# Feed-forward norms behind the first matrix, and cumulative decays made once per layer

## The chip, the cores and the metric

The kernel runs on one core of a Trainium2 chip. The metric is the device time of one execution in microseconds (us); the median of several runs is compared. The core has TensorE (matrix products into PSUM), VectorE, ScalarE, GpSimd (POOL) and SyncE, each with its own instruction stream; they meet at semaphores. All weights and activations are float32.

## The reference, cut to what matters

One inference step of a 2-layer decoder trunk for 256 prompt tokens and 32 sample tokens (8 requests of 4), 288 columns in all. A layer is

```python
x = x + 0.5 * swiglu(rmsnorm(x, f1n), f1w13, f1w2)
mix, ... = token_mixing(rmsnorm(x, mn), ...)     # state-space branch beside attention branch
x = x + mix                                      # mix = merged @ w_o
x = x + 0.5 * swiglu(rmsnorm(x, f2n), f2w13, f2w2)
...
def rmsnorm(x, g):                               # over the 1024 features of a token
    y = xf * lax.rsqrt(jnp.mean(xf * xf, axis=-1, keepdims=True) + NORM_EPS)
    return y * g
def swiglu(x, w13, w2):
    a, b = jnp.split(x @ w13, 2, axis=-1)
    return (jax.nn.silu(a) * b) @ w2
```

The state-space branch has 8 groups of 4 heads and works in chunks of 128 tokens. For every head it needs `a_cs = cumsum(dt * a_head)` over a chunk, `decay = exp(a_cs[l] - a_cs[s])` for l >= s, and `exp(a_cs)`. Both token sets share the weights, and the outputs also hold the updated caches and states.

## The kernel before

Activations lie features-on-partitions: `x` is [128, 8 tiles, 288]. Every weight is loaded as float32 into one of two buffers, `w_raw[s]`, in units of 128x2048. ScalarE rounds it to `w_hi` (`high_unit`), VectorE or POOL computes the remainder `w_lo` (`low_unit`), and the activation is split into `u_hi` and `u_lo` in the same way. `product` (lines 1467 to 1469) makes one 128x128 by 128x288 step of three matmuls: hi by hi, hi by lo, lo by hi. So each step that this document counts is one of these matmuls, a unit is 16 products or 48 steps, and a pair is one unit in each buffer. The semaphores `raw_in`, `hi_ready`, `lo_ready` and `unit_done` pass a unit from SyncE's load to ScalarE, VectorE and TensorE, and back.

Order in a layer: norm 1, W13 (11 pairs), W2 (5 pairs and one of half width), norm 2, the input projections, convolution and attention, the state-space stage, gated norm, output projections and `w_o`, norm 3, W13 (11 pairs), W2.

A norm: `add_to_x` adds the product to `x` (4 adds), ScalarE squares `x`, TensorE sums the squares over partitions with a matrix of ones (`norm`, 8 matmuls, shown as 16 pieces in float32), ScalarE takes the root, VectorE the reciprocal and the normalized `full`, ScalarE rounds it to `u_hi`, VectorE forms `u_lo`. Only then does the first matrix start. In W13, unit 0 holds the gate columns a (PSUM banks 0 and 1) and unit 1 the value columns b (banks 2 and 3). ScalarE takes `silu` of the banks, VectorE the product `hidden` and its split.

The state-space stage, per group: VectorE multiplies a triangle by the step sizes (`a_tri`, line 1245) and spreads them (`a_exp`). TensorE makes from these the segment sums (line 1836) and the cumulative sums (lines 1842 to 1845), ScalarE takes their exponentials (`dec`, `e_off`, `e_s`). VectorE forms `xdt` and `xdte`, masks `dec` (line 1290), and TensorE makes the outputs (line 1863), turns the old states, applies them (line 1890) and makes the new states' products (line 1898), from which VectorE updates the states in place (line 1337). Between these TensorE works on the weights of the gates (`fill`, 24 products a group). At the start of a group it waits for the state updates before it turns the keys (`b_turned`).

SyncE issues all loads in one written order: states for the coming groups, then weight units. The loads of a unit wait until its buffer's remainder has been taken. At the top of the layer loop it loads the layer's vectors.

Of the kernel before, what the change touches and what calls it, by code (L numbers as in the profile page):

```python
# [17 lines left out]
F32 = mybir.dt.float32  # L18
# [51 lines left out]
W_LINE = 384  # L70

# [115 lines left out]
def trunk(nc, x_prompt, x_sample, cache_kv_w128, cache_kv_w512, cache_kv_w2048, state_conv, state_ssm,  # L187
# [9 lines left out]

    SKEWED = P * (W_LINE + 1)
# [50 lines left out]
    dt_fm = place("dt_fm", [HEADS, TP + P], at=attn_at)  # L249
    dt_raw = place("dt_raw", [P, 3, HEADS])  # L250
# [51 lines left out]
    hidden = r("hidden", [P, 2, T])  # L302
    y_out = place("y_out", [P, 2, D], at=F_AT)
# [22 lines left out]
    a_tri = [r(f"a_tri{n}", [P, HPG, P]) for n in range(2)]  # L326
    xdt = r("xdt", [P, 2, 256])
    cbm = r("cbm", [P, 2, P])
    r = Plan(R1 + 16384)
    dec = [r(f"dec{n}", [P, HPG, P]) for n in range(2)]  # L330
# [3 lines left out]
    a_exp = r("a_exp", [P, 256])  # L334
# [6 lines left out]
    four = r("four", [P, 3, 4, TS])  # L341
    cbm_s = r("cbm_s", [TS, TS])
    a_tri_s = r("a_tri_s", [TS, HPG, TS])
    dec_s = r("dec_s", [TS, HPG, TS])
    a_exp_s = r("a_exp_s", [TS, 256])
    e_s = r("e_s", [P, 2, TS + NB])
    off_s = r("off_s", [P, 2, TS])
    assert r.now <= R2, r.now - R2
# [8 lines left out]
    with ExitStack() as ctx:  # L357
# [23 lines left out]
        row_evac = sem("row_evac", ROWS, 4)  # L381

# [22 lines left out]
        to_end_ready = sem("to_end_ready", 1)  # L405

# [101 lines left out]
        def _(sp):  # L508
# [28 lines left out]
            with sp.Fori(0, DEPTH) as l:  # L537
# [87 lines left out]

                def side(n):
# [50 lines left out]
        def _(act):  # L677
# [10 lines left out]
            def norm(l, n, ready, m):  # L688
# [11 lines left out]
                for part in range(4):  # L700
                    tiles = slice(2 * part, 2 * part + 2)
                    wait(act, normed_part, l, 4 * n - 3 + part)
                    act.activation(u_hi[:, tiles], full[:, tiles], ACT.Copy).then_inc(u_hi_ready.sem, 1)

            def swiglu(l, m0, e0, n0):
                def body(i):
                    high_unit(0, l * PAIRS + (m0 + 1 + i))

                    act.wait_ge(unit_done[0].sem, l * PAIRS + (m0 + 2 + i))
                    act.wait_ge(evac[1].sem, l * EVACS + (e0 + 1 + i))  # L710
                    act.activation(silu_a[:], ps[:, 0:2, 0:T], ACT.Silu).then_inc(evac[0].sem, 1)
                    high_unit(1, l * PAIRS + (m0 + 1 + i))
                with act.Fori(0, PAIRS_W13) as i:
                    body(i)
                with act.Fori(0, PAIRS_W2 - 1) as i:
                    high(l * PAIRS + (PAIRS_W13 + m0 + 1 + i))
                high_unit(0, l * PAIRS + (m0 + PAIRS_W13 + PAIRS_W2))
# [10 lines left out]
            with act.Fori(0, DEPTH) as l:  # L728
# [3 lines left out]
                norm(l, 1, R_W2B - ROWS, m)  # L732
                swiglu(l, M_W13A, E_W13A, 0)
# [141 lines left out]
                for g in range(G):  # L875
                    wait(act, seg_product, l, g + 1)
# [1106 lines left out]
```

## Time and profile before

| | us |
|---|---|
| median of 3 runs | 2260.61 (2260.49 to 2263.87) |
| the profiled execution | 2262.05 |
| its span, first to last instruction | 2260.4 |
| TensorE busy | 2063.5 (91%) |
| VectorE busy | 1223.6 (54%) |
| ScalarE busy | 1012.9 (45%) |
| mean granted TensorE clock | 0.958 of full |

PE is TensorE, DVE VectorE, ACT ScalarE, SP SyncE. A line such as L1337 is a line of the kernel before. Matmuls are pipelined and the ends of their records are modelled, so the distance between starts tells their pace. In the chain, pieces follow one another without overlap.

### The profile page before, as it was taken

How to read it: one execution, taken by the hardware profiler on the slowest of the kernel's cores; microseconds unless marked ns; L12 is line 12 of the kernel's file. 1: busy time of each engine (PE TensorE's matmuls, PEld its weight loads, DVE VectorE, ACT ScalarE, POOL GpSimd, SP SyncE). 2: the span in 40 equal slices, each digit the busy share in tenths (PEclk: the TensorE clock that was granted, in tenths of full speed). 3: DMA queues.
4: the chain of work that ended last, by engine and by line, in shares of the span. 5: the costliest groups of instructions: out<-in, count | busy, mean ns of one | idle time of the engine just before them, and what ended most of it. 6: DMA issues, size and time to landing. Idle time of an engine off the chain costs nothing.

```text
span 2260.4 us, 38368 instructions
## 1 busy us (share of the span) xinstructions
PE 2063.5 (91%) x15028; PEld 1951.5 (86%) x15028; DVE 1223.6 (54%) x1944; ACT 1012.9 (45%) x1159; POOL 303.3 (13%) x138
## 2 busy tenths in 40 slices
PE   6999899997999896999899998998899998889996
PEld 5999898886888886999889998897788887879996
DVE  3554545775776543554355435457857757335443
ACT  3553333465445422554355434345645453245532
POOL 2000001221111364000000000021201015530000
PEclk9999998998999998999999999899899998999998
DMA  6544464432445243354435446434234442425541
GB/s 189 174 159 167 120 198 142 144 111 76 136 155 165 94 149 112 130 167 165 137 130 167 149 140 188 158 123 144 94 97 151 157 146 94 149 93 167 167 150 57
DMA packets 258375, 317.06 MB, mean 140 GB/s; under 512 B 9182, under 2 KB 232990, under 8 KB 258154
## 3 DMA queue, kind: packets, MB, share of 16 engines
q1 hardware_dynamic: 249800, 287.94, 39.7%
q0 software_dynamic: 7776, 26.73, 3.3%
q8 instruction: 76, 1.25, 0.2%
q10 hardware_dynamic: 680, 0.80, 0.1%
q14 instruction: 43, 0.35, 0.0%
HBM read 291.46 MB, written 26.33 MB: 141 GB/s over the span
## 4 chain that ended last, share of the span: by engine, by line
PE 72%; issue 11%; DVE 6%; ACT 4%; POOL 3%; DMA 1%; DVEq 1%; SPq 1%; POOLq 0%; ACTq 0%
PE ps L1467 19%; PE ps L1469 19%; PE ps L1468 19%; PE ps L1568 4%; POOL w_lo L1394 3%; ACT w_hi L686 2%; PE ps L1890 2%; DVE w_lo L960 2%; PE ps L1552 1%; PE ps L1836 1%; PE ps L1545 1%; PE ps L1898 1%; PE ps L1863 1%; PE ps L1772 1%; DMA w_raw<-in_ffn_w_dram 1%
## 5 line engine op out<-in xcount | busy, mean ns | idle before, releaser
L1467 PE MATMUL ps<-u_hi,w_hi 128*128 128x288 f32 x2736 | 833.5, 305 | 52.2 <-DVE u_lo L987 39.8
L1468 PE MATMUL ps<-u_lo,w_hi 128*128 128x288 f32 x2736 | 819.4, 299 | 0.0
L1469 PE MATMUL ps<-u_hi,w_lo 128*128 128x288 f32 x2736 | 816.4, 298 | 0.0
L686 ACT ACTIVATE w_hi<-w_raw 128x2048 fp32r<-128x2048 f32 x249 | 476.4, 1913 | 647.5 <-PE ps L1469 621.1
L960 DVE TENSOR_TENSOR w_lo<-w_raw,w_hi 128x2048 fp32r<-128x2048 f32 x196 | 449.2, 2292 | 574.0 <-ACT w_hi L686 573.9
L1467 PEld LDWEIGHTS ps<-u_hi,w_hi 128*128 128x128 f32 x2736 | 525.0, 192 | 64.5 <-issue 59.9
L1469 PEld LDWEIGHTS ps<-u_hi,w_lo 128*128 128x128 f32 x2736 | 526.9, 193 | 0.0
L1468 PEld LDWEIGHTS ps<-u_lo,w_hi 128*128 128x128 f32 x2736 | 526.4, 192 | 0.0
L1394 POOL TENSOR_TENSOR w_lo<-w_raw,w_hi 128x2048 fp32r<-128x2048 f32 x53 | 244.2, 4608 | 410.9 <-ACT w_hi L686 410.8
L1467 PE MATMUL ps<-h_hi,w_hi 128*128 (+1 forms) x704 | 208.4, 296 | 14.7 <-DVE w_lo L960 14.7
L1469 PE MATMUL ps<-h_hi,w_lo 128*128 (+1 forms) x704 | 207.4, 295 | 0.0
L1468 PE MATMUL ps<-h_lo,w_hi 128*128 (+1 forms) x704 | 207.3, 294 | 0.0
L1467 PEld LDWEIGHTS ps<-h_hi,w_hi 128*128 128x128 f32 x704 | 132.0, 188 | 17.4 <-DVE w_lo L960 11.5
L1469 PEld LDWEIGHTS ps<-h_hi,w_lo 128*128 128x128 f32 x704 | 132.0, 188 | 0.0
L1468 PEld LDWEIGHTS ps<-h_lo,w_hi 128*128 128x128 f32 x704 | 132.0, 188 | 0.0
L1431 POOL DMA_DIRECT2D out_dram<-kv_p x6 | 4.1, 681 | 848.6 <-DVE kv_s L1119 848.4
L1140 DVE SCALAR_TENSOR_TENSOR acc<-flat,conv_wt,acc 128x312 f32<-128x312 f32 x192 | 104.5, 586 | 7.3
L686 ACT ACT_TABLE_LOAD x45 | 57.7, 1283 | 73.4 <-DMA w_raw<-in_ffn_w_dram 73.3
L1467 PE MATMUL ps<-y_hi,w_hi 128*128 128x288 f32 (+1 forms) x256 | 79.0, 308 | 9.8 <-POOL w_lo L1394 9.8
L1468 PE MATMUL ps<-y_lo,w_hi 128*128 128x288 f32 (+1 forms) x256 | 77.7, 303 | 0.0
L1469 PE MATMUL ps<-y_hi,w_lo 128*128 128x288 f32 (+1 forms) x256 | 77.5, 303 | 0.0
L1890 PEld LDWEIGHTS ps<-flat,h_t 128*128 128x128 f32 x512 | 59.9, 192 | 14.7 <-ACT h_t L907 14.7
(274 smaller groups left out, 2529.1 us busy)
## 6 DMA issues: line engine op xcount, KB each, us to landing
w_raw<-in_ffn_w_dram SPq DMA_DIRECT2D x128, 1024.0 KB, 5.0
w_raw<-in_w_in_dram SPq DMA_DIRECT2D x82, 1024.0 KB, 5.6
h<-in_state_ssm_dram SPq DMA_DIRECT2D x32, 512.0 KB, 4.7
out_dram<-h POOLq DMA_DIRECT2D x32, 512.0 KB, 3.7
w_raw<-in_w_ssd_out_dram SPq DMA_DIRECT2D x16, 1024.0 KB, 4.9
kv_in<-in_cache_kv_w_dram SPq DMA_DIRECT2D x32, 256.0 KB, 4.2
w_raw<-in_w_o_dram SPq DMA_DIRECT2D x8, 1024.0 KB, 5.0
w_raw<-in_ffn_w_dram SPq DMA_DIRECT2D x8, 512.0 KB, 3.4
```

Source lines behind the costliest of these rows:

```text
L686: act.activation(w_hi[s][:], raw[s][:], ACT.Copy).then_inc(hi_ready[s].sem, 1)
L960: dve.tensor_tensor(w_lo[s][:], raw[s][:], w_hi[s][:].bitcast(F32), ALU.subtract)\
L1140: last = dve.scalar_tensor_tensor(out=dst, in0=src, scalar=tap, in1=dst, op0=ALU.mult, op1=ALU.add)
L1394: pool.tensor_tensor(w_lo[s][:], raw[s][:], w_hi[s][:].bitcast(F32), ALU.subtract)\
L1467: pe.matmul(out, wh, hi, start=first, stop=False)
L1468: pe.matmul(out, wh, lo, start=False, stop=False)
L1469: return pe.matmul(out, wl, hi, start=False, stop=last)
L1545: last = pe.matmul(ps[:, bank, 0:T], ones, src[:, k, :], start=(n == 0), stop=(n == len(tiles) - 1))
L1552: last = pe.matmul(ps[:, 0, 0:T], ones, full[:, k, :], start=(k == 0), stop=(k == KD - 1))
L1568: return pe.transpose(out, src, square[0:p, 0, 0:p])
L1772: last = pe.matmul(ps[half, 6 + n % 2, 0:P], kv_p[:, kt, g, 1, i * HD:(i + 1) * HD], pt_p[n % 2][:, g, kt, :], start=(g == 0 and kt == 0), ...
L1890: last = pe.matmul(ps[:, 3, at:at + OFF_W], h0_t[:, b, :], fc[:, TP + b * NT:TP + b * NT + OFF_W], start=True, stop=True)
```

## The change

Three things are changed, each in both layers.

*The lead.* Norms 1 and 3 no longer stand ahead of W13. `lead` splits `x` times the gain straight into `u_hi` and `u_lo`; TensorE starts W13's first pair with it, into banks 4 to 7. The squares are made meanwhile, added on VectorE from eight tiles to two, and summed by two matmuls into bank 3 after the first pair. The reciprocal root then scales what comes out of the matrix: `a_normed` and `b_normed`, one VectorE product each per pair, before `silu` and the gate. Norm 2 stays as it was.

*The tail.* The last unit of W2 and of `w_o` runs bank by bank, and the adds to `x` follow every two banks. W2's half-width pair is split at half width, and the first half of the following unit is split before the adds.

*The cumulative decays.* Cumulative sums of all heads are made once a layer by five small matmuls after the step sizes, copied to `sums_fm` and `sums_tm`, stored to DRAM by a transfer on ScalarE's queue and loaded back group by group, spread over partitions, by four transfers on SyncE's queue (`decay_sums`). VectorE forms the differences, at most zero, straight in `dec`.

```diff
 SyncE
+def decay_sums(g):
+    if g:
+        wait(sp, seg_ready, l, g)
+    else:
+        wait(sp, sums_out, l, 16)
+        wait(sp, o_s_copied, l, 1)
+    heads = slice(HPG * g, HPG * g + HPG)
+    sp.dma_start(sums[:]..., decay_dram[heads, 0:TP].unsqueeze(0).broadcast_to((P, HPG, TP)))
+    sp.dma_start(sums_s[:], decay_dram[heads, TP:].unsqueeze(0).broadcast_to((TS, HPG, TS + NB)))
+    for j in range(2):
+        sp.dma_start(e_sums[g % 2][64 * j:64 * j + 64], decay_dram[heads, P:]...)
...
+decay_sums(0)
 for n in range(4):
     side(n)
...
 for t in range(3):
     states(t)
+decay_sums(1)
 for g in range(G):
+    if g + 2 < G:
+        decay_sums(g + 2)
     for t in range(2 * g + 3, min(2 * g + 5, KI)):
         states(t)
 ScalarE
+def lead(l, n, ready, gain, m):
+    for o in range(4):
+        wait(act, row_evac, l, ready + o + 1)
+        for k in (2 * o, 2 * o + 1):
+            last = act.activation(u_hi[:, k, :], x[:, k, :], ACT.Copy, scale=vecs[:, gain + k:gain + k + 1])
+        last.then_inc(u_raw_hi.sem, 1)
+    high_unit(1, m)
+    for o in range(4):
+        act.activation(full[:, 2 * o:2 * o + 2, :], x[:, 2 * o:2 * o + 2, :], ACT.Square)
+    high_unit(0, m + 1)
+    act.activation(warm[:], eps[:], ACT.Sqrt)
+    wait(act, sum_ready, l, n)
+    act.activation(rms[:], ps[:, SUM_BANK, 0:T], ACT.Sqrt, bias=eps[:], scale=1.0 / D)
...
+    wait(act, vec_ready, l, 1)
-    norm(l, 1, R_W2B - ROWS, m)
+    lead(l, 1, R_W2B - ROWS, V_F1, m)
...
-    last = act.activation(dec[c][:], ps[:, 4 + c, :].rearrange("p (h c) -> p h c", h=HPG), ACT.Exp)
+    last = act.activation(dec[c][:], dec[c][:], ACT.Exp)
+    act.activation(sums_fm[:], ps[0:HEADS, 7, 0:CS_W], ACT.Copy).then_inc(sums_ready.sem, 1)
...
+    act.dma_start(decay_dram, sums_fm[:]).then_inc(sums_out.sem, 16)
 VectorE
+def lead(l, n, gain, m):
+    for o in range(4):
+        wait(dve, u_raw_hi, l, 4 * (n // 2) + o + 1)
+        for k in (2 * o, 2 * o + 1):
+            last = dve.scalar_tensor_tensor(out=u_lo[:, k, :], in0=x[:, k, :], scalar=vecs[:, gain + k:gain + k + 1],
+                                            in1=u_hi[:, k, :].bitcast(F32), op0=ALU.mult, op1=ALU.subtract)
+        last.then_inc(u_ready.sem, 1)
+    low_unit(1, m)
+    wait(dve, squared, l, 4 * n)
+    dve.tensor_tensor(full[:, 0:4, :], full[:, 0:4, :], full[:, 4:8, :], ALU.add)
+    dve.tensor_tensor(full[:, 0:2, :], full[:, 0:2, :], full[:, 2:4, :], ALU.add)
+    low_unit(0, m + 1)
+    wait(dve, rms_ready, l, n)
+    dve.reciprocal(rinv[:], rms[:])
+def gate(i, bank):
+    dve.wait_ge(unit_done[0].sem, l * PAIRS + (m0 + 2 + i))
+    dve.tensor_tensor(a_normed[:], ps[:, bank:bank + 2, 0:T], rinv_2, ALU.mult).then_inc(a_ready.sem, 1)
+def value(i, bank):
+    dve.wait_ge(unit_done[1].sem, l * PAIRS + (m0 + 2 + i))
+    dve.tensor_tensor(b_normed[:], ps[:, bank:bank + 2, 0:T], rinv_2, ALU.mult).then_inc(b_taken.sem, 1)
+    dve.wait_ge(silu_ready.sem, ...)
+    dve.tensor_tensor(hidden[:], silu_a[:], b_normed[:], ALU.mult)
+    split(hi, lo, hidden[:]).then_inc(h_ready.sem, 1)
+with dve.Fori(1, PAIRS_W13) as i:
+    gate(i, 0)
+    low_unit(0, l * PAIRS + (m0 + 1 + i))
+    value(i, 2)
+    low_unit(1, l * PAIRS + (m0 + 1 + i))
...
+wait(dve, early_hi, l, n0 // PAIRS_W13 + 1)
+dve.tensor_tensor(w_lo[0][:, D:], raw[0][:, D:], w_hi[0][:, D:].bitcast(F32), ALU.subtract)
+def add_to_x(l, m_end, n0, factor, following=None):
+    for o in range(4):
+        if following is not None and o == 2:
+            dve.wait_ge(hi_ready[0].sem, following + 1)
+            dve.tensor_tensor(w_lo[0][:, 0:D], raw[0][:, 0:D], w_hi[0][:, 0:D].bitcast(F32), ALU.subtract)
+        if o < 3:
+            wait(dve, banks_done, l, n0 + o + 1)
+        else:
+            wait(dve, unit_done[1], l, m_end)
+        dve.scalar_tensor_tensor(out=x[:, 2 * o:2 * o + 2, :], in0=ps[:, 2 * o:2 * o + 2, 0:T], ...)
...
-    dve.tensor_scalar(a_tri[c][:, h, :], tri, da[:, c, HPG * g + h:HPG * g + h + 1], None, ALU.mult)
+    dve.tensor_scalar(dec[c][:, h, :], sums[:, h, c, :], sums_tm[:, c, HPG * g + h:HPG * g + h + 1], 0.0,
+                      ALU.subtract, ALU.min)
+low_unit(0, m + M_W13B)
-add_to_x(l, M_WO + PAIRS_WO, 1.0)
-norm(l, 3, V_F2)
+add_to_x(l, M_WO + PAIRS_WO, B_WO, 1.0)
+lead(l, 3, V_F2, m + M_W13B)
 POOL
-with pool.Fori(PAIRS_SIDE, PAIRS_SIDE + PAIRS_G + PAIRS_SO + PAIRS_AO + PAIRS_WO) as i:
+with pool.Fori(PAIRS_SIDE, PAIRS_SIDE + PAIRS_G + PAIRS_SO + PAIRS_AO + PAIRS_WO - 1) as i:
 TensorE
+wait(pe, row_evac, l, ready + 3)
+panel_unit(0, l * PAIRS + m0, (l, n), 4)
+panel_unit(1, l * PAIRS + m0, None, 4)
+wait(pe, squares_added, l, n // 2 + 1)
+for k in range(2):
+    last = pe.matmul(ps[:, SUM_BANK, 0:T], ones, full[:, k, :], start=(k == 0), stop=(k == 1))
+panel_unit(0, l * PAIRS + (m0 + 1))
+wait(pe, rms_ready, l, n)
+panel_unit(1, l * PAIRS + (m0 + 1))
+with pe.Fori(2, PAIRS_W13) as i:
+    for s in range(2):
+        taken = b_taken if s else a_ready
+        pe.wait_ge(taken.sem, l * taken.per + (h - PAIRS_W13 + i))
+        panel_unit(s, l * PAIRS + (m0 + i))
...
+for c in range(2):
+    pe.matmul(ps[0:HEADS, 7, c * P:(c + 1) * P], da[:, c, :], tri, start=True, stop=True)
+pe.matmul(ps[0:HEADS, 7, TP:CS_W], da[0:TS, 2, :], tri_sel_s, start=True, stop=True)
+pe.matmul(ps[:, 4, 256:320], tri, da[:, 0:2, :].rearrange("p c h -> p (c h)"), start=True, stop=True)
+pe.matmul(ps[0:TS, 4, 320:352], tri_s, da[0:TS, 2, :], start=True, stop=True)
...
-    last = pe.matmul(ps[:, 4 + c, :], sgt, a_tri[c][:].rearrange("p h c -> p (h c)"), start=True, stop=True)
-    pe.matmul(ps[:, 6, t * P:(t + 1) * P], a_exp[:, t * P:(t + 1) * P], tri, start=True, stop=True)
-    pe.matmul(ps[:, 6, 256 + t * 40:256 + (t + 1) * 40], a_exp_s[:, t * P:(t + 1) * P], tri_sel_s, ...)
-    pe.matmul(ps[0:TS, 6, 336:464], sgt_s, a_tri_s[:].rearrange("p h c -> p (h c)"), start=True, stop=True)
```

## Rows read from the trace of the kernel before

**Rows 1.** The page: busy us, share, instructions; the chain by engine.
```profile
PE 2063.5 (91%) x15028; PEld 1951.5 (86%) x15028; DVE 1223.6 (54%) x1944; ACT 1012.9 (45%) x1159; POOL 303.3 (13%) x138
...
PE 72%; issue 11%; DVE 6%; ACT 4%; POOL 3%; DMA 1%; DVEq 1%; SPq 1%; POOLq 0%; ACTq 0%
```

**Rows 2.** Busy time by stage: state-space; projection to second feed-forward; between layers.
```profile
core 0: us, PE busy (x) PEld busy (x) DVE busy (x) ACT busy (x) POOL busy (x), PEclk, DMA share, GB/s
...
541.70:747.00 205.30, 197.50 (x1612) 175.17 (x1611) 141.24 (x442) 97.36 (x163) 18.23 (x22) 1.00 0.43 141
...
892.00:907.20 15.20, 4.36 (x18) 2.96 (x16) 11.37 (x11) 7.83 (x10) 4.86 (x2) 0.86 0.26 82
...
1125.20:1145.40 20.20, 9.75 (x33) 7.64 (x31) 12.93 (x20) 11.46 (x15) 0.00 (x0) 0.75 0.25 80
```

**Rows 3.** The chain in one group: start us, us, what.
```profile
644.05 1.72 PE ps L1836 x4
...
647.42 0.48 PE ps L1568 x3
...
651.08 0.43 PE ps L1856 x2
...
665.71 1.07 PE ps L1898 x16
...
670.41 1.72 PE ps L1836 x4
```

**Rows 4.** VectorE in order of time, same group's end: start, us, what.
```profile
666.85 4.22 DVE L1337 SCALAR_TENSOR_TENSOR h<-h,e_s,ps 128x128 f32<-128x128 f32 x16
...
671.28 0.42 DVE L1268 TENSOR_TENSOR xdt<-ps,dt 128x256 f32<-128x256 f32 x1 [0.20 <-issue]
...
676.14 0.27 DVE L1293 TENSOR_TENSOR dec_s<-dec_s,cbm_s 32x128 f32<-32x128 f32 x1
```

**Rows 5.** ScalarE in order of time, the first half of that group.
```profile
642.65 0.41 ACT L866 ACTIVATE silu_z<-ps 128x288 f32<-128x288 f32 x1 [5.32 <-PE ps L1469]
...
648.32 0.59 ACT L891 ACTIVATE b_diag<-ps,pick 128x128 f32<-128x128 f32 x2
```

**Rows 6.** VectorE in order of time, at the turn from W13 to W2.
```profile
184.34 2.29 DVE L960 TENSOR_TENSOR w_lo<-w_raw,w_hi 128x2048 fp32r<-128x2048 f32 x1 [4.17 <-ACT w_hi L686]
186.97 0.75 DVE L1010 TENSOR_TENSOR hidden<-silu_a,ps 128x576 f32<-128x576 f32 x1 [0.34 <-issue]
```

**Rows 7.** The page's transfers: xcount, KB each, us to landing.
```profile
h<-in_state_ssm_dram SPq DMA_DIRECT2D x32, 512.0 KB, 4.7
```

**Rows 8.** VectorE and TensorE in order of time, projection to second feed-forward.
```profile
892.25 2.75 DVE L1022 SCALAR_TENSOR_TENSOR x<-ps,x 128x576 f32<-128x576 f32 x4 [22.59 <-PE ps L1469]
...
900.54 5.90 DVE L995 SCALAR_TENSOR_TENSOR full<-x,vecs,rinv 128x288 f32<-128x288 f32 x4
...
893.78 4.15 PE L1552 MATMUL ps<-full,square 128*128 128x288 f32 x16 [1.56 <-ACT full L693]
907.25 0.58 PE L1467 MATMUL ps<-u_hi,w_hi 128*128 128x288 f32 x1 [9.32 <-DVE u_lo L987]
```

**Rows 9.** Busy time, two microseconds after that start (columns as rows 2).
```profile
911.00:913.00 2.00, 2.00 (x10) 2.00 (x9) 0.00 (x1) 0.51 (x1) 0.00 (x0) 0.50 0.00 0
```

**Rows 10.** TensorE in order of time, the first W2's tail, second half.
```profile
253.29 0.40 PE L1467 MATMUL ps<-h_hi,w_hi 128*128 128x288 f32 x1 [1.20 <-DVE w_lo L960]
```

**Rows 11.** ScalarE and TensorE in order of time, between the layers.
```profile
1124.47 1.91 ACT L686 ACTIVATE w_hi<-w_raw 128x2048 fp32r<-128x2048 f32 x1 [4.91 <-DMA w_raw<-in_ffn_w_dram]
1128.46 1.28 ACT L693 ACT_TABLE_LOAD   x1 [2.08 <-issue]
1129.75 2.40 ACT L693 ACTIVATE full<-x 128x576 f32<-128x576 f32 x4
...
1142.35 0.58 PE L1467 MATMUL ps<-u_hi,w_hi 128*128 128x288 f32 x1 [5.33 <-DVE u_lo L987]
```

**Rows 12.** VectorE and TensorE in order of time, at the start.
```profile
28.34 0.53 DVE L1039 TENSOR_TENSOR lines<-ps,line_mask 4x384 f32<-4x384 f32 x1
...
39.17 0.58 PE L1467 MATMUL ps<-u_hi,w_hi 128*128 128x288 f32 x1 [5.32 <-DVE u_lo L987]
```

More of the change, by code:

```diff
@@ L325, in trunk @@
     h0_t = r("h0_t", [P, NB, P])
-    a_tri = [r(f"a_tri{n}", [P, HPG, P]) for n in range(2)]
-    xdt = r("xdt", [P, 2, 256])
-    cbm = r("cbm", [P, 2, P])
+    sums = r("sums", [P, HPG, 2, P])
+    e_sums = [r(f"e_sums{n}", [P, 2, E_W]) for n in range(2)]
+    sums_s = r("sums_s", [TS, HPG, TS + NB])
+    r = Plan(R1 + 33024)
+    dec = [r(f"dec{n}", [P, HPG, P]) for n in range(2)]
+    four = r("four", [P, 3, 4, TS])
+    dec_s = r("dec_s", [TS, HPG, TS])
+    assert r.now <= R2
     r = Plan(R1 + 16384)
-    dec = [r(f"dec{n}", [P, HPG, P]) for n in range(2)]
     b_tm = r("b_tm", [P, 2, NS])
@@ L707, in body, with swiglu, silu @@
+            def swiglu(l, m0, n0):
+                def silu(i):
+                    act.wait_ge(a_ready.sem, l * a_ready.per + (n0 + 1 + i))
+                    act.activation(silu_a[:], a_normed[:], ACT.Silu).then_inc(silu_ready.sem, 1)
+                high_unit(1, l * PAIRS + (m0 + 1))
+                silu(0)
+                with act.Fori(1, PAIRS_W13) as i:
                     high_unit(0, l * PAIRS + (m0 + 1 + i))
-                    act.wait_ge(unit_done[0].sem, l * PAIRS + (m0 + 2 + i))
@@ L940, in _ @@
                 high_unit(0, m + M_W13B)
-                norm(l, 3, R_WO, m + M_W13B)
-                swiglu(l, M_W13B, E_W13B, PAIRS_W13)
+                lead(l, 3, R_WO, V_F2, m + M_W13B)
+                swiglu(l, M_W13B, PAIRS_W13)
             wait(act, row_evac, DEPTH, 0)
@@ L1473, in u_part, with panel_unit @@
                 pe.wait_ge(u_ready.sem, u_ready.at(l, 4 * n - 3 + part))
-            def panel_unit(s, m, norm=None):
+            def panel_unit(s, m, norm=None, bank=0):
                 pe.wait_ge(lo_ready[s].sem, m + 2)
@@ L1482, in panel_unit, with panels @@
                             u_part(*norm, k // 2)
-                        last = product(ps[:, 2 * s + o, 0:T], s, k * 256 + o * P, u_hi[:, k, :], u_lo[:, k, :],
+                        last = product(ps[:, bank + 2 * s + o, 0:T], s, k * 256 + o * P, u_hi[:, k, :], u_lo[:, k, :],
                                        k == 0, k == KD - 1)
                 last.then_inc(unit_done[s].sem, 1)
-            def panels(l, m0, e0, n, norm=None):
+            def panels(l, m0, e0, n):
                 settle(pe)
@@ L1506, in row_unit, with end_by_bank, tail_by_bank, step @@
                 end.then_inc(unit_done[s].sem, 1)
+            def end_by_bank(s, k0, hi, lo):
+                for o in range(KD):
+                    for k in range(2):
+                        last = product(ps[:, o, 0:T], s, k * D + o * P, hi[:, k0 + k, :], lo[:, k0 + k, :], False, k == 1)
+                    if o % 2:
+                        last.then_inc(unit_done[s].sem if o == KD - 1 else banks_done.sem, 1)
+            def tail_by_bank(m, k0, hi, lo):
+                def step(s, o):
+                    return product(ps[:, o, 0:T], s, o * P, hi[:, k0 + s, :], lo[:, k0 + s, :], False, s == 1)
+                pe.wait_ge(lo_ready[0].sem, m + 2)
+                for o in range(KD):
+                    last = step(0, o)
+                last.then_inc(unit_done[0].sem, 1)
+                pe.wait_ge(lo_ready[1].sem, m + 2)
+                for o in range(KD):
+                    last = step(1, o)
+                    if o % 2:
+                        last.then_inc(unit_done[1].sem if o == KD - 1 else banks_done.sem, 1)
             def rows(l, m0, n, hi, lo, ready, tail=0, low_banks=None):
```

230 lines of the change are left out of this document (134 added, 96 removed).

## The prediction

> **What bounds the kernel now.** I read four views in this order. The page says that TensorE is busy for 2063.5 us of a span of 2260.4, and that 72% of the chain that ended last is its own [rows 1]. So time goes only where TensorE does less work or stands still less. The table of busy time by stage says where it stands still [rows 2]: it fills 197.5 of the 205.3 us of the state-space stage, but 4.36 of the 15.2 us between the mixer's last projection and the second feed-forward, and 9.75 of the 20.2 us between the layers. These two holes hold norms, and their mean granted clock (0.86 and 0.75) is below full. The third view is the chain inside one group of heads: TensorE goes from piece to piece without a wait, so the group is paced by its work [rows 3]. The fourth is the order of time on VectorE and ScalarE in the same groups [rows 4, 5], because what they need becomes the limit when TensorE needs less.
>
> Units used below. A 128x288 product step costs 0.133 us: the 24 between 647.90 (647.42 + 0.48) and 651.08 take 3.18 us [rows 3]. A weight unit is 48 steps, 6.4 us. Splitting one takes VectorE 2.29 us [rows 6] and ScalarE 1.91 us [rows 11].
>
> **Part 1, the decays.** Per group TensorE loses the segment and exponent products (lines 1836 to 1845): 644.05 to 647.42, 3.37 us [rows 3]. All 16 groups would give 53.9 us if nothing else took over. Something does. After the state products (line 1898, end 665.71 + 1.07 = 666.78) VectorE updates the states from 666.85 to 671.07, forms the weighted inputs from 671.28, and ends the masked decays at 676.14 + 0.27 = 676.41 [rows 4]: a chain of 9.63 us that the change keeps. TensorE reaches the output products 7.46 us after a group's segment products begin (651.08 + 0.43 − 644.05), so at 677.87 in the group that begins at 670.41 [rows 3]. Without the 3.37 us it is there at 674.5 and must wait until 676.41. The gain is 677.87 − 676.41 = 1.46 us, less a hand-over: 1.4. ScalarE is no tighter: from the last side copy to the end of the key copies it takes 642.65 to 648.91 [rows 5], and its exponentials come no later than before. The first group of a layer has no state update before it. There VectorE's part is 671.28 to 676.41 without the gate product (some 0.7), 4.4 us, against 7.46: 3.0, and I take 2.9. A layer gains 2.9 + 7 x 1.4 = 12.7, two layers **25.4 us**.
>
> Added in its place: four loads a group on SyncE's queue (512, 20 and 2 x 86 KB). State loads of 512 KB land after 4.7 us [rows 7]. Each group's loads are issued once the group before it has used the buffer, in the middle of a group, and are wanted in the middle of the next, some 24 us later. State and weight loads queued behind them wait for the group's end anyway. I cost them at nothing; without that cover each group would pay a landing, 5 us. Five small products of the step sizes per layer: no row shows them; between nothing and five of the segment pieces at 0.43 us (1.72 / 4 [rows 3]) I take 1 us a layer: **−2 us**. ScalarE's three copies and one store lie in idle time; without it, 2 us.
>
> **Part 2, the lead of the second feed-forward.** Now the adds start at 892.25, when the projection ends; 16 column-sum pieces run from 893.78 to 897.93; four of the normalized products take 5.90 us; the first product starts at 907.25 [rows 8]. After the change the adds follow the banks, 12 steps (1.6 us) apart. VectorE splits W13's unit 0 first: its buffer is free when the last unit starts (892.2 − 6.4 = 885.8), ScalarE's half ends at 887.7, VectorE's at 890.0. The adds of 0.69 us (2.75 / 4) catch up, and the last ends at 892.95. Then come eight low products; no row shows them. The like ones with two tensor inputs take 5.90 / 4 = 1.48 us at worst, and half an add, 0.34, is the best; I take 0.47, nearest to the add. The first pair is ready at 893.95, so the first product starts 13.3 us earlier. Before, the first 24 steps ran at half clock (10 started in 2 us [rows 9], some 0.24 us each): 2.6 us, which a rest of 1.8 us should not cost, since the column sums after such a rest (893.78) took 0.26 us a piece. Back come the pace of the first pairs (0.3) and a column sum of four pieces within the stream (1.0). Net 14.6, twice: **29.2 us**. If the clock falls all the same, 5 us less; with low products at 1.48, 16 us less.
>
> **Part 3, the mix norm and the end.** Half-width tail splits remove the wait of 1.20 us before the tail's second half [rows 10], which then ends at 255.3. Adds by bank, the last two behind a half split on VectorE, end at 257.05 instead of 259.5 (256.7 + 2.75). The column sums follow TensorE and close at 259.5 instead of 262.4: 2.9, twice: **5.8 us**. The final norm waits for the adds alone: **2.4 us**.
>
> **Part 4, between the layers.** Here the weights are late: ScalarE waits for them until 1124.47 [rows 11], and SyncE's order is unchanged. VectorE now waits for ScalarE's first half (1.05 by width) with all four adds queued behind; two half splits of 1.2 and the adds end at 1130.7. Then it jumps to the loop's top (2.08 us on ScalarE [rows 11]; VectorE's jump isn't shown: 0 to 4, I take 2), copies the gains (0.5), and ScalarE loads a table (1.28 [rows 11]) that was hidden before; copy and low pair follow. First product 1136.2 against 1142.35 [rows 11]; less the column sum: **4.9 us**.
>
> The Trainium skill, ScalarE: Activation LUTs, "What ACT_TABLE_LOAD costs", adds a drain of about 1.38 us to each switch. The trace disagrees: the load at 1128.46 lasts 1.28 and the next activation begins at 1129.75. By the page this term and the next would each be 1.4 us smaller.
>
> **Part 5, the start.** VectorE's bias lines end at 28.87, so the gains are there at 29.4; table load, copy and low pair put the first product at 32.4 instead of 39.17 [rows 12]: 6.8, less the column sum, plus a faster pace of the low pairs: **6.0 us**. The weights then meet the bias table's transfer earlier; up to 2 us may go.
>
> **Part 6, the W13 loop.** VectorE gets two products with the reciprocal, each like the gate product of 0.75 us [rows 6]. From the end of unit 1 it does the value product, the gate, its split (0.75 + 0.2 + 2.3) and then the weight split: 5.6 us of TensorE's 6.4. The loop stays TensorE's, with 0.8 us to spare. At the turn to W2 that order costs: there unit 1's weights are due after 3.2 us. They are late by 1.15 now (186.65 against 185.5 [rows 6]), and by 2.45 then. Four times 1.3: **−5.2 us**.
>
> Sum: 25.4 − 2 + 29.2 + 5.8 + 2.4 + 4.9 + 6.0 − 5.2 = 66.5 us. The profiled execution took 2262.05 us, 1.65 of it outside the span; that gives 2195.5. The median of the runs stands 1.4 us below it: **2194 us**.
>
> **The rivals.** *The decays bring nothing:* the loads arrive late, or VectorE's chain grows by 1.4 us. For it: some of the loads are in pieces of 160 and 672 bytes. Against: 24 us of lead. 2194 + 25 = 2219. *TensorE stays the limit in the state-space stage* and all 53.9 us come, against [rows 4]: 2194 − 28 = 2166. *The longer value step overruns the W13 loop:* each of 40 pairs pays what exceeds the 0.8 us; 0.3 to 0.6 us over cost 12 to 24: 2206 to 2218. It decides the sign beyond 66.5 / 40 = 1.7 us a pair, that is when VectorE's 5.6 us exceed 8.1, so with value and gate products of over 2 us instead of 0.75: at 8.6 us, 2280. *A drain after each table load:* two loads are uncovered, 2 x 1.4: 2197; this is the skill's rule, and the rows show no drain. *The lead brings nothing,* TensorE waiting for the sum as before: 2194 + 40 = 2234; against it, its first products need the low pairs alone.
>
> **Numbers.** Forecast with its sizes some us off (2182 to 2206) 0.64; drain 0.06; loop overrun 0.10; decays nothing 0.10; TensorE stays the limit 0.04; lead nothing 0.02; no change 0.02; slower 0.02. The range, 2180 to 2218, holds the first three and leaves out the others. Under 0.2% (4.5 us) a difference can't be told from none. Faster 0.96, same 0.02, slower 0.02.
>
> **What would show it.** Right: groups of about 24.2 us in which TensorE waits some 2 us, for the updated states and the masked decays; the first product of the second feed-forward 2 us after the projection, at full clock; a wait of 2.4 us at each turn from W13 to W2; some 12 us of rest between the layers. Wrong: VectorE or ScalarE waiting for the decay loads, TensorE waiting inside the W13 loop, half clock after the projection, or low products far from 0.47 us.

## The result, and the profile after

The changed kernel takes 2231.93 us (median of 4 runs, 2229.12 to 2235.49) against 2261.1 (2260.49 to 2263.87): ratio 0.9869, interval 0.9852 to 0.9887. It is 29 us faster where 66 were forecast, and lies outside the range of 2180 to 2218. The profiled execution took 2232.02 us, its span 2230.3.

Three lines of the page after, the first two as in [rows 1], the third its row of TensorE's granted clock in 40 slices:

```profile
PE 2026.2 (91%) x14776; PEld 1932.7 (87%) x14776; DVE 1267.4 (57%) x2000; ACT 900.1 (40%) x1101; POOL 285.3 (13%) x134
...
PE 64%; issue 11%; DVE 9%; DMA 6%; POOL 3%; ACT 3%; DVEq 2%; SPq 1%; POOLq 0%; ACTq 0%
...
PEclk9999998998989999999999999898989999999998
```

TensorE is busy for 37 us less, although 16 times 3.37 = 54 us of its products are gone. The view of cores says where a part is: the mean granted clock is lower.

```profile
core 0: 2230.3 us, clock 0.948
```

Before it was 0.958 of 2260.4 us. What is missing from full clock adds up to 0.042 x 2260.4 = 95 us before and 0.052 x 2230.3 = 116 us after: 21 us more.

The table compares the two traces stage by stage. A stage begins at TensorE's first product or turn of it; a W2 stage begins where its first pair comes to unit 1, so that the wait at the turn falls in the stage before. "Forecast" is the sum of the prediction's terms that fall in a stage.

| stage | before, us | after, us | gain | forecast |
|---|---|---|---|---|
| start and first W13, layer 0 | 186.69 | 186.26 | 0.4 | 4.7 |
| W2, mix norm, input projections, layer 0 / 1 | 147.5 / 147.5 | 144.3 / 146.4 | 3.2 / 1.1 | 2.9 / 2.9 |
| step sizes, attention, layer 0 / 1 | 205.9 / 206.0 | 211.8 / 212.4 | -5.9 / -6.4 | -1.0 / -1.0 |
| state-space, layer 0 / 1 | 207.6 / 207.6 | 207.3 / 206.6 | 0.3 / 1.0 | 12.7 / 12.7 |
| gates to the end of the second W13, layer 0 / 1 | 307.7 / 311.0 | 294.3 / 294.4 | 13.3 / 16.6 | 13.3 / 13.3 |
| second W2, layer boundary, first W13 of layer 1 | 233.9 | 229.0 | 4.9 | 3.6 |
| second W2 of layer 1, end | 99.2 | 97.5 | 1.6 | 2.4 |

The gains add up to 30.1, the difference of the two spans. At the second feed-forward and between the layers the lead brings what was said or more; at the start it brings 0.4 us instead of 4.7. The state-space stage brings 1.3 us instead of 25.4. That is 24 of the 36 us that are missing. The attention stage is 10 more in this trace; in the control further down (after_again) it loses 0.3 and 2.2 us instead of 5.9 and 6.4, so most of that part did not come back.

Busy time by stage after (columns as [rows 2]): state-space in layers 0 and 1, and the second W13 of layer 0.

```profile
542.33:749.66 207.33, 185.35 (x1512) 171.26 (x1513) 138.56 (x428) 98.54 (x164) 19.35 (x24) 0.93 0.56 164
...
1631.75:1838.34 206.59, 184.06 (x1512) 169.51 (x1513) 138.47 (x428) 98.54 (x164) 19.37 (x24) 0.94 0.56 165
...
896.22:1044.00 147.78, 145.38 (x1085) 144.85 (x1085) 96.29 (x87) 56.23 (x43) 0.00 (x0) 1.00 0.48 158
```

Before, this stage ran at a granted clock of 1.00 [rows 2]. Now it is 0.93 and 0.94: 0.07 x 207 = 14.5 us and 0.06 x 207 = 12.4 us are missing from full clock in a stage where 12.7 were to be gained. Where the clock falls is seen on TensorE in order of time, in one pair of groups (start, us, what, and in brackets how long it had waited and for what):

```profile
592.41 0.44 PE L1737 MATMUL ps<-square,flat 128*128 128x128 f32 x2 [0.73 <-DVE h L1468]
...
596.83 0.67 PE L2015 MATMUL ps<-xdte,b_tm 128*128 128x256 f32 x2 [0.68 <-ACT b_diag L968]
...
597.75 1.09 PE L2022 MATMUL ps<-dec,xdt 128*64 128x128 f32 x16 [0.25 <-DVE dec_s L1424]
...
610.91 2.99 PE L2049 MATMUL ps<-flat,h_t 128*128 128x28 f32 x16 [2.32 <-ACT h_t L984]
...
616.26 0.44 PE L1601 MATMUL ps<-u_lo,w_hi 128*128 128x288 f32 x1
616.50 0.44 PE L1602 MATMUL ps<-u_hi,w_lo 128*128 128x288 f32 x1
...
625.94 1.09 PE L2022 MATMUL ps<-dec,xdt 128*64 128x128 f32 x16 [1.29 <-DVE dec_s L1424]
...
644.10 0.44 PE L1737 MATMUL ps<-square,flat 128*128 128x128 f32 x2 [0.73 <-DVE h L1468]
```

The short waits for updated states (0.73) and masked decays (0.25 and 1.29) are those that the prediction named. Two others are not: 0.68 us for a key copy of ScalarE's (`b_diag`), and 2.32 us for the second turned state (`h_t`). Behind the latter the next 16 pieces take 2.99 us instead of 1.97, and products follow at 0.24 us each instead of 0.133: that is the lower level, 1.2 GHz (granted clock 1.00 from 600.00 to 608.50, 0.55 from 610.90 to 618.20). A group begins with the turn of its keys, here at 590.08, 619.11 and 641.77. The first takes 29.0 us; the second has no wait for `h_t` and takes 22.7. The pair takes 51.7 us, against 51.2 before. ScalarE in order of time shows what was late:

```profile
606.60 0.68 ACT L947 ACTIVATE silu_z<-silu_z 128x576 f32<-128x576 f32 x1
...
608.03 1.91 ACT L727 ACTIVATE w_hi<-w_raw 128x2048 fp32r<-128x2048 f32 x1 [0.75 <-DMA w_raw<-in_w_in_dram]
609.85 1.01 ACT L984 ACTIVATE h_t<-ps 128x1024 f32<-128x1024 f32 x1
```

TensorE had turned the state by 607.4. ScalarE copies it at 609.85, since in its order the split of a weight unit stands ahead, and that unit was still on its way. Before, the same order cost TensorE 1.45 us in every second group, at full clock and with the unit landed in time: its split began at 660.88 without a wait. So 1.45 us are the order's alone, and the rest is the late unit's.

### The profile page after: what moved, and what is told of

It is laid out like the page before. It is cut to its first block, busy times and chain, and to the rows that moved or that the text cites. A ratio compares the mean times of both kernels' runs of the same rounds, so it can differ in the third digit from the quotient of the medians.

```text
span 2230.3 us, 37820 instructions
## 1 busy us (share of the span) xinstructions
PE 2026.2 (91%) x14776; PEld 1932.7 (87%) x14776; DVE 1267.4 (57%) x2000; ACT 900.1 (40%) x1101; POOL 285.3 (13%) x134
## 4 chain that ended last, share of the span: by engine, by line
PE 64%; issue 11%; DVE 9%; DMA 6%; POOL 3%; ACT 3%; DVEq 2%; SPq 1%; POOLq 0%; ACTq 0%
PE ps L1600 18%; PE ps L1602 17%; PE ps L1601 17%; POOL w_lo L1527 3%; PE ps L1737 3%; DMA w_raw<-in_w_in_dram 3%; PE ps L2049 2%; DVE w_lo L1037 2%; ACT w_hi L727 2%; DMA out_dram<-h 1%; DVE h L1468 1%; PE ps L2057 1%; PE ps L1700 1%; DMA w_raw<-in_ffn_w_dram 1%; PE ps L1928 1%
## 5 line engine op out<-in xcount | busy, mean ns | idle before, releaser
L727 ACT ACTIVATE w_hi<-w_raw 128x2048 fp32r<-128x2048 f32 x237 | 453.6, 1914 | 752.3 <-PE ps L1602 726.1
L1037 DVE TENSOR_TENSOR w_lo<-w_raw,w_hi 128x2048 fp32r<-128x2048 f32 x188 | 430.4, 2289 | 393.5 <-ACT w_hi L727 393.4
L1527 POOL TENSOR_TENSOR w_lo<-w_raw,w_hi 128x2048 fp32r<-128x2048 f32 x49 | 226.0, 4613 | 396.0 <-ACT w_hi L727 395.9
L2049 PEld LDWEIGHTS ps<-flat,h_t 128*128 128x128 f32 x512 | 67.3, 211 | 21.0 <-ACT h_t L984 21.0
L2049 PE MATMUL ps<-flat,h_t 128*128 128x28 f32 x512 | 68.7, 288 | 17.9 <-ACT h_t L984 17.9
L1116 DVE TENSOR_TENSOR b_normed<-ps,rinv 128x576 f32<-128x576 f32 x44 | 33.3, 757 | 84.5 <-PE ps L1602 84.5
```

The source lines that it names most:

```text
L727: act.activation(w_hi[s][:], raw[s][:], ACT.Copy).then_inc(hi_ready[s].sem, 1)
L1037: dve.tensor_tensor(w_lo[s][:], raw[s][:], w_hi[s][:].bitcast(F32), ALU.subtract)\
L1116: dve.tensor_tensor(b_normed[:], ps[:, bank:bank + 2, 0:T], rinv_2, ALU.mult)\
L1527: pool.tensor_tensor(w_lo[s][:], raw[s][:], w_hi[s][:].bitcast(F32), ALU.subtract)\
L2049: last = pe.matmul(ps[:, 3, at:at + OFF_W], h0_t[:, b, :], fc[:, TP + b * NT:TP + b * NT + OFF_W], start=True, stop=True)
```

## The experiments

**Theory A:** the waits that take the place of TensorE's removed work, above all the one for a copy that stands behind a load on ScalarE, let the granted clock fall, and half clock takes the gain back. **Theory B (rival):** the decay loads delay the weight units, and this paces the groups, whatever the clock. The later kernels were measured in three sets, each on another chip and each beside the kernel before: only_dec, only_lead, hfirst and dummy; noload, hfirst_turn, all3 and shift; lead_hfirst, zlate and after_again. The kernel before had a median of 2261 us beside the first result and of 2266 us beside each of these sets, so ratios are compared.

### One part alone: only_dec and only_lead

The kernel before with the hunks of one part of the diff.

> The kernel before with the cumulative decays alone; no lead, no tail. The prediction's Part 1: 25.4 - 2 us faster than before, 2237. Theory A (the waits that take the place of TensorE's removed work let the granted clock fall, and half clock takes the saved time back): the state-space stage stays within 2 us of 205.3 in both layers although TensorE has 3.4 us less work in each group, with 8 to 15 us of each stage at half clock where before had none; the five added products and a later cache load cost 3 to 6 us a layer ahead of it, so 2264 to 2273, slower than before. Theory B (the decay loads hold up the weight loads): also no gain, but at full clock, with ScalarE's weight split waiting for its load in every second group.

Measured: 2255.19 us, ratio 0.9941 (0.9917 to 0.9965). Faster by 11 us, not slower as A had put it: from the cached keys to the state-space stage it took 187 us in both layers, 188 in the kernel before, so the 3 us lost there in the changed kernel are not the decays' alone. The state-space stage, busy time in both layers:

```profile
541.48:743.74 202.26, 182.72 (x1512) 168.47 (x1513) 138.47 (x428) 98.32 (x164) 19.34 (x24) 0.95 0.58 168
1644.14:1843.72 199.58, 179.56 (x1513) 165.67 (x1513) 138.56 (x428) 98.35 (x164) 19.38 (x24) 0.96 0.58 171
```

Gains of 5.3 and 8.0 us with 10 and 8 us missing from full clock. The sums, 15 and 16 a layer, are above the forecast of 12.7, so not all that was missing held TensorE up.

This run also shows that the wait for `h_t` need not grow. It is 1.46 to 1.88 us here, 1.46 in five of the eight places, and the clock fell behind seven of them. What is new ahead of it are the short waits, 0.73, 0.68 and 0.26 us in the group with its keys at 589.22. Those alone (hfirst below) leave the clock at 1.00, and so did the 1.45 us alone in the kernel before.

> The kernel before with lead and tail alone; the decays stay as they were. The prediction's parts 2 to 6 give 29.2 + 5.8 + 2.4 + 4.9 + 6.0 - 5.2 = 43 us: 2218. From the two traces, stage by stage without the state-space stage and what lies just ahead of it: 2219 to 2226. If lead and decays act on each other (a different phase of the clock) the sum of both single gains differs from the 29 us of the whole change by more than 5.

Measured: 2228.91 us, ratio 0.9838 (0.9816 to 0.986): 37 us, close to the forecast of 43 for these parts. The single gains add up to 48 us; the whole change gives 29, and 41 in the control below. One cause is seen here: the old state-space code, unchanged, ran at 0.95 and 0.98 of full clock, 217.2 and 211.3 us instead of 207.6, behind waits of 1.45 us (1.73 in two places) like those that had cost no clock before:

```profile
532.24:749.47 217.23, 208.49 (x1624) 184.63 (x1625) 141.45 (x442) 98.02 (x164) 19.28 (x24) 0.95 0.41 134
1623.68:1834.95 211.27, 202.36 (x1625) 179.41 (x1625) 141.45 (x442) 98.19 (x164) 19.39 (x25) 0.98 0.41 137
```

### The copy ahead of the late weights: hfirst

```diff
 ScalarE
+                        if t and g % 2 == 0:
+                            side_high(3 * g + 1)
                         side(3 * g + 1 + t)
-                        if t == 0 and g % 2 == 0:
-                            side_high(3 * g + 1)
 VectorE, behind the masked decays
+                    if g % 2:
+                        side_low(3 * g - 2)
 VectorE, behind the next group's differences
-                    if g % 2 == 0:
-                        side_low(3 * g + 1)
```

> The changed kernel with one reordering in the state-space stage: in every even group ScalarE copies the second turned state before it splits the weight unit that is still on its way, and VectorE takes that unit's remainder in the next group, behind the masked decays. Theory A (ScalarE's copy stands in line behind a load; TensorE's wait of 2.3 us for it and the half clock behind it eat the gain): both go, groups of 23 to 24 us, 184 to 194 us for the stage, 2192 to 2206. Theory B (the weights themselves are late): TensorE then waits for weights in the fill products instead, and the time stays within 5 us of 2232.

Measured: 2190.07 us, ratio 0.9654 (0.9628 to 0.968). ScalarE copies at 603.01 and TensorE goes on at 604.09 without a listed wait (first two lines ScalarE, third TensorE); below them, busy time of the stage in both layers.

```profile
603.01 1.03 ACT L984 ACTIVATE h_t<-ps 128x1024 f32<-128x1024 f32 x1 [0.16 <-PE ps L1737]
...
603.97 1.91 ACT L727 ACTIVATE w_hi<-w_raw 128x2048 fp32r<-128x2048 f32 x1
...
604.09 1.97 PE L2049 MATMUL ps<-flat,h_t 128*128 128x28 f32 x16
```
```profile
540.11:729.54 189.43, 173.65 (x1512) 160.52 (x1513) 138.06 (x428) 98.74 (x164) 19.29 (x24) 1.00 0.62 180
1612.26:1801.69 189.43, 173.66 (x1512) 160.52 (x1513) 138.09 (x428) 98.56 (x164) 19.33 (x24) 1.00 0.61 180
```

Full clock in both layers, the same 189.43 us twice, and groups of 23.5 us (587.97 to 611.48 to 634.99). The decay loads are all there, so B falls: the weights come in time once nothing waits behind them. The edit also moves VectorE's remainder of that unit; in the changed kernel it ended at 612.27 and VectorE then waited 1.67 us for TensorE, so the remainder held nothing up there.

### More work, less time: dummy

```diff
                         filled = fill(filled, 3 if t else 8)
+                        if t and g % 2 == 0:
+                            for _ in range(6):
+                                for _ in range(3):
+                                    pe.matmul(ps[:, 6, 0:T], u_hi[:, 0, 0:P], u_hi[:, 1, :], start=True, stop=True)
                         wait(pe, h0_t_ready, l, tile + 1)
```

> The changed kernel with more work for TensorE: in every even group 18 products that nobody reads, 2.4 us in all, ahead of the second old-state product, where it waits 2.3 us for ScalarE. If the clock is what takes the gain back (theory A), the products that replace a wait keep it up, and the kernel gets faster with more work: 8 to 24 us, 2208 to 2224. If the wait alone paces the groups (theory B), nothing moves: 2229 to 2236.

Measured: 2209.59 us, ratio 0.9759 (0.9737 to 0.9782). The order on ScalarE is that of the changed kernel. TensorE makes 144 more product steps, worth 19 us, and the kernel is faster than the changed one; the stage:

```profile
537.43:735.77 198.34, 182.54 (x1585) 170.01 (x1585) 138.42 (x428) 98.47 (x164) 19.29 (x24) 1.00 0.59 172
1612.71:1811.27 198.56, 182.76 (x1584) 170.04 (x1585) 138.53 (x428) 98.36 (x164) 19.33 (x24) 1.00 0.58 171
```

It is 9.0 and 8.0 us shorter than in the changed kernel (6.2 and 9.3 against the control's stages below), at full clock. Under B nothing should have moved. So the clock holds some 6 to 9 us of each stage, and the place of the copy, which the unread products now fill, another 9 (198.4 to 189.4).

### Without the loads: noload

```diff
-                    if g + 2 < G:
-                        decay_sums(g + 2)
```

The waits for the loads end with the second, so the outputs are not the reference's.

> The changed kernel without the decay loads of groups 2 to 7 in each layer: these groups compute with the sums of group 0 or 1, so their states and outputs are not the reference's. The prediction's cost of nothing for the loads: ScalarE's second state copy and TensorE's wait of 2.3 us for it stay, with the same fall of the clock; 2228 to 2237. If the loads' traffic makes the weight units late (theory B), the weight unit lands some 2 us earlier, the wait shrinks to the 1.45 us of before, and 8 to 25 us are gained.

Measured: 2230.01 us, ratio 0.9834 (0.9807 to 0.9861), the stage 207.8 and 208.4 us at 0.94 and 0.93. ScalarE still waits for the weight unit, and TensorE for ScalarE (first line ScalarE, second TensorE):

```profile
609.97 1.91 ACT L725 ACTIVATE w_hi<-w_raw 128x2048 fp32r<-128x2048 f32 x1 [1.29 <-DMA w_raw<-in_w_in_dram]
...
612.84 3.56 PE L2047 MATMUL ps<-flat,h_t 128*128 128x28 f32 x16 [2.86 <-ACT h_t L982]
```

The ratio lies between the two measured for the changed kernel (0.9869 and, below, 0.9816), so the decay loads cost nothing that shows, as the prediction had it. Nor do they make the unit late: in only_dec all of them are there, and ScalarE waits for the unit once in the two layers, for 0.31 us. What makes it late in the changed kernel stays open.

### What the decays are worth with the clock held up: lead_hfirst, and a control

lead_hfirst is only_lead with the edit of hfirst; after_again is the changed kernel, unedited.

> Lead and tail alone (the decays as before), with the reordering of hfirst in the old state-space code. TensorE's wait of 1.45 us in every second group goes, and with it all half clock of this stage: 207.6 - 4 x 1.45 = 202 us in both layers, 2200 to 2208. Beside hfirst it prices the cumulative decays with the clock held up: by the prediction's Part 1 (VectorE's chain instead of 3.37 us of TensorE's work in each group) 10 to 14 us a stage, so hfirst's 189 us against some 201; if the decays were worth nothing even at full clock, this kernel would be as fast as hfirst, 2190.

Measured: 2209.18 us, ratio 0.9752 (0.9724 to 0.9779), the old state-space code at full clock:

```profile
536.40:738.05 201.65, 198.82 (x1624) 176.63 (x1625) 141.10 (x442) 98.60 (x164) 19.36 (x25) 1.00 0.44 144
1612.30:1813.79 201.49, 198.82 (x1624) 176.63 (x1625) 141.09 (x442) 98.44 (x164) 19.37 (x24) 1.00 0.44 144
```

Against hfirst's 189.43 the decays are worth 12.2 and 12.1 us a stage. The prediction said 12.7.

> The changed kernel as it is, again, as a control on this chip: 1.3% less than the kernel before in the same rounds, with 10 to 15 us of each state-space stage at half clock in its trace. A stage without half clock would say that the loss of the first profile was an accident of that one execution.

Measured: 2225.21 us, ratio 0.9816 (0.9787 to 0.9844), the stage 204.5 and 207.9 us at 0.96 and 0.93. The gain differs by half a per cent between the two measurements; the fall of the clock in this stage is there in both. From the cached keys to the state-space stage the control takes 186.8 and 187.4 us, where the first trace has 191.0 and 191.6 and the kernel before 187.9 and 188.1.

### The turn to W2 and the five products: hfirst_turn and all3

hfirst_turn peels the last pair of W13 on VectorE; all3 also moves the five added products behind the first four sets of turned keys and values.

```diff
-                with dve.Fori(1, PAIRS_W13) as i:
+                with dve.Fori(1, PAIRS_W13 - 1) as i:
...
+                gate(PAIRS_W13 - 1, 0)
+                low_unit(0, l * PAIRS + (m0 + PAIRS_W13))
+                low_unit(1, l * PAIRS + (m0 + PAIRS_W13))
+                value(PAIRS_W13 - 1, 2)
```

> The kernel hfirst with another order at the turn from W13 to W2: after the last pair VectorE takes the remainder of unit 1 before the value product and its split. The prediction's Part 6 (2.45 us wait at each turn, 1.15 before the change): 1.2 us less at each of four turns, and no half clock behind it, where the traces show 12.6 us for the next two units instead of 11.1 in three turns: 5 to 10 us faster than hfirst, 2180 to 2186. Rival: what is taken from the turn comes back as a wait for the value product, since TensorE needs the banks after one unit; then no gain.

Measured: 2183.51 us, ratio 0.9638 (0.9609 to 0.9667): 6.6 us under hfirst, though the intervals overlap. The trace decides: one turn in hfirst, then the same in hfirst_turn (TensorE, where the first W2 pair comes to unit 1 and where the next pair begins, 72 steps later).

```profile
1028.00 0.40 PE L1600 MATMUL ps<-h_hi,w_hi 128*128 128x288 f32 x1 [2.40 <-DVE w_lo L1037]
...
1040.58 0.39 PE L1600 MATMUL ps<-h_hi,w_hi 128*128 x1 [1.25 <-DVE w_lo L1037]
```
```profile
1023.69 0.40 PE L1604 MATMUL ps<-h_hi,w_hi 128*128 128x288 f32 x1 [1.21 <-DVE w_lo L1037]
...
1034.76 0.40 PE L1604 MATMUL ps<-h_hi,w_hi 128*128 x1 [1.26 <-DVE w_lo L1037]
```

The wait is back at 1.21, and the stretch behind it takes 11.07 us instead of 12.58: 1.2 of wait and 1.5 of clock. The wait is 1.21 at all four turns; the slow stretch stood behind two of the four in hfirst.

> hfirst_turn, and the five products of the step sizes moved behind the first four turned keys and values, so that they run while VectorE copies those. If the 2.9 us that each layer loses between the input projections and the cached keys are these products on the path (1.5 us) and the clock behind them, 3 to 6 us are gained in all: 2175 to 2183. Rival: the loss is a fall of the clock that comes from elsewhere; then within 2 us of hfirst_turn.

Measured: 2182.67 us, ratio 0.9633 (0.9612 to 0.9655): within 1 us of hfirst_turn, so the rival holds. From the step sizes to the cached keys it takes 18.7 and 20.1 us against 19.4 and 20.8: 0.7 a layer is all that the place of the products is worth.

### VectorE's chain: zlate

```diff
-                    if g:
-                        times_z(g - 1)
                     wait(dve, dec_ready, l, g + 1)
...
                         .then_inc(m_ready.sem, 1)
+                    if g:
+                        times_z(g - 1)
```

> all3 with VectorE's gate product (0.75 us) behind the masked decays instead of ahead of them. If VectorE's chain from the state updates to the masked decays is what TensorE waits for in these groups (1.17 us in the odd ones, 0.25 in the even ones behind a ScalarE wait of 0.69), each odd group gets 0.7 us shorter and each even one up to 0.25: 5 to 8 us, 2175 to 2178. If TensorE's own work or ScalarE is the limit, nothing moves: 2181 to 2185.

Measured: 2171.3 us, ratio 0.9584 (0.955 to 0.9618), the fastest here: 4% under the kernel before. The stage takes 186.64 us in both layers; TensorE's wait for the masked decays in odd groups falls from 1.16 (all3) to 0.50 us:

```profile
603.89 0.44 PE L1742 MATMUL ps<-square,flat 128*128 128x128 f32 x2 [0.72 <-DVE h L1473]
...
608.56 1.09 PE L2031 MATMUL ps<-dec,xdt 128*64 128x128 f32 x16 [0.50 <-DVE dec_s L1427]
...
626.72 0.44 PE L1742 MATMUL ps<-square,flat 128*128 128x128 f32 x2 [0.72 <-DVE h L1473]
```

That group takes 22.8 us instead of 23.5, so VectorE's chain was the limit there. In even groups that wait is gone (0.24 before), and the one for ScalarE's key copy (0.68) stays. The two stages explain 5.5 us (189.4 in all3); the other 6 are in stages that the edit doesn't touch, where the clock stood higher in this set (0.968 over the span against 0.961).

### Only later: shift

The kernel before with 13 products that nobody reads ahead of the first group of each layer.

> The kernel before with 13 products that nobody reads ahead of the first group of each layer, 1.73 us, and nothing else. If a fall of the clock depends only on the waits themselves, the state-space stage keeps its 205 us at full clock, and the kernel takes 2 x 1.7 us more: +2 to +5. If it depends on where the waits of 1.45 us fall in time (the lead alone, with the old state-space code, lost 10.2 us of one stage and 3.4 of the other at half clock, before lost none), the clock falls inside one stage or both: +6 to +25.

Measured: 2269.29 us, ratio 1.0031 (1.0013 to 1.0048): +3.3 us. The clock fell once in each stage, early (means of 0.99), and not again. The outcome lies in the first band, and the trace shows a little of the second. Three of the ten executions took 2278 to 2281 us at a lower mean clock (0.951 and 0.952; the others 0.954 to 0.958). That is the second band; no trace shows where their clock fell.

## Why the prediction was wrong

**Part 1, the step that failed.** "ScalarE is no tighter" was read from the first half of a group alone, and "without a wait" from rows that skip the second. The chain of that same group, between the rows shown in [rows 3], leaves TensorE for 5.2 us:

```profile
658.52 0.41 ACT silu_z L866
...
659.15 1.14 issue
660.29 0.68 ACT silu_z L869
660.98 1.80 ACT w_hi L686
662.78 0.92 ACT h_t L907
...
663.74 1.97 PE ps L1890 x16
```

In the second half of every second group, ScalarE's copy of a turned state stands behind the split of a weight unit. TensorE already lost 1.45 us to it; in the changed kernel it loses 1.46 in the first group of a layer and 2.3 to 2.7 in the other three, where the unit is also late. And no term of the sum priced the clock in this stage: the prediction itself said that TensorE would wait some 2 us a group, and took full clock. Half clock accounts for up to 14 and 12 us, almost the whole gain of 12.7 a layer; dummy shows 9 and 8 of them (6 and 9 against the control). With ScalarE's order as it was and the clock held up (dummy), 9 of the 12.7 are there (207.6 to 198.4).

What the prediction did reckon is right: with the copy moved the groups take 23.5 us (24.2 forecast; the wait for the copy is gone too), TensorE waits 0.7 to 1.2 us at the states and at the masked decays, and the decays are worth 12.1 us a stage (12.7). That the clock took it is shown by dummy, that ScalarE's order was behind it by hfirst. That hfirst as a whole, at 2190 us, lies next to the forecast of 2194 is chance: some 12 us of its gain are the removed waits for the copy, which the forecast never counted (207.6 to 201.6 a stage in lead_hfirst), and other terms of the sum did not come.

**The added products and loads.** The loads cost nothing, as noload shows. From the step sizes to the cached keys the stage grew by 2.8 and 3.0 us, not 1.0: its mean granted clock is 0.84 where it was 0.91, 0.16 x 20.8 - 0.09 x 18.0 = 1.7 us, and the rest is near the 1.0 set down. At one clock the products cost a little more: at 0.91 the stretch takes 19.4 us in layer 0 of the control and 18.0 in the kernel before. The attention stage lost another 3.1 and 3.4 us, forecast as nothing: TensorE waits 2.82 us for a cached-value load (1.68 before) and the clock falls behind it. In only_dec the same stage lost nothing, and in the control neither, though it waits 2.56 and 3.27 us for that load. So it is no cost of the decays, nor of that wait alone; why it came in the first trace stays open.

**Part 2, right.** The first product of the second feed-forward comes 2.0 us after the projection (894.22 to 896.22), and its W13 runs at 1.00. The eight low products take 3.51 / 8 = 0.44 us each (0.47 assumed). VectorE in order of time:

```profile
892.20 2.08 DVE L1153 SCALAR_TENSOR_TENSOR x<-ps,x 128x576 f32<-128x576 f32 x3
894.55 0.76 DVE L1153 SCALAR_TENSOR_TENSOR x<-ps,x 128x576 f32<-128x576 f32 x1 [0.27 <-PE ps L1602]
895.22 3.51 DVE L1085 SCALAR_TENSOR_TENSOR u_lo<-x,vecs,u_hi 128x288 fp32r<-128x288 f32 x8
```

With the turn in it, 13.3 us were forecast a layer and 13.3 and 16.6 came. In layer 1 the kernel before had 18.8 us missing from full clock, 15.4 in layer 0.

**Parts 3 and 4.** W2 to the end of the input projections gained 3.2 us in layer 0 (2.9 forecast); in layer 1 half clock behind the turn took 1.5 of it. Between the layers the first product comes 2 us sooner than forecast (counted from the second W2 pair: 67.6 us where the kernel before took 75.9 and 69.8 were forecast). That is what VectorE's way to the loop's top was set at, and it takes no time (last add, first copy of the next layer):

```profile
1119.68 0.75 DVE L1153 SCALAR_TENSOR_TENSOR x<-ps,x 128x576 f32<-128x576 f32 x1
1120.34 0.28 DVE L1177 COPY conv_wt<-ps 128x128 f32<-128x128 f32 x1
```

The Trainium skill, ScalarE: Activation LUTs, "What ACT_TABLE_LOAD costs", would add a drain of about 1.38 us to each switch of table. The trace again shows none: the load at 28.81 lasts 1.28 us and the next activation begins at 30.11. Nor does one stand ahead of a load: the one at 592.75 begins 0.02 us behind the end of the activation before it. The rival that rested on it is out.

**Part 5, half right.** The first product comes at 32.10 (32.4 forecast), but no faster pace came with it: its first 24 products take 5.92 us, 0.24 each. And the second pair's unit 1 is 2.16 us late, the "up to 2 us" that the prediction left out of its sum, and half clock follows (0.74 from 57.39 to 64.00):

```profile
57.39 0.37 PE L1600 MATMUL ps<-u_hi,w_hi 128*128 128x288 f32 x1 [2.16 <-DVE w_lo L1037]
```

**Part 6, right in mechanism.** The loop of W13 stays TensorE's. The wait at the turn is 2.36 to 2.40 us (2.45 forecast, from 1.21 before). The clock is what was left out: behind three of the four turns the 72 steps up to the next pair take 12.6 us instead of 11.1.

So the waits were found in their places but for ScalarE's two, and priced by their length. That is too low: where waits rose from 1.2 or 1.5 us to 2.2 or more, the stretch behind them mostly ran at half clock, and at three of the four turns a wait of 2.4 us cost 3.9. Nor must a single wait grow for that, as only_dec shows.

## What to carry to other kernels

Work taken from the engine that sets the time turns into waits unless the next limit is far off, and the granted clock in the rows behind such waits is part of their price: give it a term. Before counting on the new limit, read the order of every other engine over a whole period of the loop, and ask which copy stands behind a transfer. When removed work brings little, put unread work into the new wait as a test: if the time falls, the clock was the cost. Then look for an order that removes the wait itself: here it was worth more than the test (2190 us against 2210).

## What was not expected of the hardware

The same state-space code with waits of about 1.45 us in every second group kept a granted clock of 1.00 in the kernel before, 0.99 when moved later by 1.7 us, and 0.95 and 0.98 in only_lead. In only_dec waits of that length with short ones ahead of them went with 0.95 and 0.96. So the length of a wait alone does not tell whether the clock falls behind it; what else decides was not settled.

And a granted clock of 1.00 is not always a reading. After the rest at the start, 24 products took 5.92 us, the pace of the lower level, in a row that says 1.00. So does the row of the first 5 us, in which TensorE did nothing:

```profile
0.00:5.00 5.00, 0.00 (x0) 0.00 (x0) 0.44 (x2) 0.00 (x0) 0.20 (x4) 1.00 0.55 198
...
32.10:38.02 5.92, 5.92 (x24) 5.92 (x25) 5.09 (x8) 5.61 (x9) 0.41 (x1) 1.00 0.64 157
```

The trace's records of the clock begin at 38.19 us, and the view counts as full what has no record. There the spacing of the products is what tells the clock.
